# The first up group of each feed-forward: x_hi products cut by token tile, 64 matmuls of 128 columns in place of 32 of 256

## The chip, the cores and the metric

The kernel runs on one core of one Trainium2 chip. The time is the device time of one execution in microseconds: 1775.91 us, the median of 3 runs (1775.62 to 1776.52). One further execution was recorded by the hardware profiler; all rows below are from it. TensorE runs the matmuls, VectorE (DVE in the rows) and ScalarE (ACT) do the elementwise work, GpSimd (POOL) has a small part, and SyncE (SP) issues the weight transfers.

## The reference, cut to what matters

The program is a block with a recurrent mixer and a mixture of experts, and behind it two layers in which a feed-forward, a mixer and another feed-forward follow one another. Each result goes through a layer norm over the tokens' rows. There are 256 tokens of 1024 values, and four feed-forwards, each of this form:

```
def swiglu(x, w_in, w_out):
    gu = x @ w_in
    g, u = gu[..., :D_FF], gu[..., D_FF:]
    return (jax.nn.silu(g) * u) @ w_out

x = layer_norm_2(ALPHA_2 * x + 0.5 * swiglu(x, ffn_w_in[l, 0], ffn_w_out[l, 0]), ln_g[l, 0], ln_b[l, 0])
```

with D_FF = 2816. All of it is in float32.

## The kernel before

Tokens are in two tiles of 128 (`TT = 2`, `P = 128`). A feed-forward works through its 2816 hidden columns in 11 steps of 256 (`FSTEP`). A step has an up group for g, an up group for u, and a down group that adds to the output. Each float32 operand is cut into a high part and a low part of type float32r, and a product is formed as hi·hi + lo·hi + hi·lo, that is, three matmuls for each weight tile of 128x128. `x_hi` and `x_lo` hold the normed input in transposed form, [128 of D, 8 k tiles, 256 tokens]. The weights' parts are in `split_g_hi`, `split_g_lo` and so on; in the third feed-forward the names g and u are exchanged.

In a matmul of an up group the weight tile is the stationary operand (128 columns), and `x_hi` or `x_lo` the moving one, 256 columns for both token tiles. Every matmul instruction is accompanied by a weight load (rows with PEld in them).

The engines run five programs that are written out in order, and wait for one another by semaphores; no planner moves anything. On TensorE a feed-forward's first up group (`up_first`, lines 1230 to 1245) comes right behind the norm's transposes (`norm_pe`, lines 566 to 575). These are: 8 transposes of token tile 0, 8 matmuls of the identity with itself (`keep_warm`, line 564, results unused), then 8 transposes of token tile 1 in two sets of four. Each set waits for `ln_half`, which VectorE raises when half a token tile is normed. ScalarE copies each set of four from PSUM to `x_hi` (line 559) and raises `ln_evac`; VectorE takes the difference to `x_lo` (line 545) and raises `ln_lo`.

`up_first` first makes all products with `x_hi` (2 column tiles m by 8 k tiles by the two weight parts: 32 matmuls of 256 columns), then the 16 with `x_lo`. Its first matmul waits for the third of the norm's four copies (`ln_evac` at 4L+3), the one for k = 4 for the fourth. When it is done it raises `f_mm[0]`; ScalarE waits for that with silu (line 1190) and with the next split of g weights (line 1168). Behind `up_first` come the u group of the same step and then the other steps (`up`, line 1254; `down`, line 1267; `down_last`, line 1283).

Of the kernel before, what the change touches and what calls it, by code (L numbers as in the profile page):

```python
# [14 lines left out]
P = 128  # L15
T = 256
TT = T // P
D = 1024
KT = D // P
# [39 lines left out]
FF, FSTEP = 2816, 256  # L59
# [30 lines left out]
def build(nc, A, out):  # L90
# [4 lines left out]
    with ctx:  # L95
# [3 lines left out]
        def sem(name):  # L99
            return ctx.enter_context(nc.semaphore(name))  # L100
# [10 lines left out]
                  for i, part in enumerate(("hi", "lo"))] for j, kind in enumerate("gud")]  # L111
# [4 lines left out]
        x_hi, x_lo = [nc.alloc_sbuf_tensor_at(f"x_{part}", [P, KT, T], F32R, offset=parts_at + i * KT * T * 4)  # L116
                      for i, part in enumerate(("hi", "lo"))]
# [50 lines left out]
        G = {}  # L168
# [78 lines left out]
        def sync_program(sp):  # L247
# [65 lines left out]
            for t in range(TT):  # L313
                for hf in range(2):
# [27 lines left out]
        at = {n: sem("at_" + n) for n in ("k", "v", "q", "ka", "swap", "sw", "ks", "va", "qa", "s", "bias", "nm", "p", "ds", "sum", "pn", "tr",  # L342
                                          "pt", "o", "yhi", "ylo", "whi", "wlo", "iota", "dist")}
# [800 lines left out]
        def place_of(f, kind, s_):  # L1144

            return slots(f)[0 if kind == 2 and s_ == NSTEP - 1 else kind]

        def up_bank(kind, s_):
            return bank[kind if s_ == 0 else 4 + 2 * (s_ % 2) + kind]
# [75 lines left out]
        def ffn_pe(pe, f, L):  # L1225
            n_split = SPLIT_NORMS.index(L)

            def up_first():

                pe.wait_ge(f_lo[0], NSTEP * f + 1)  # L1230
                w_hi, w_lo = place_of(f, 0, 0)
                for low in range(2):
                    for m in range(2):
                        for k in range(KT):
                            if m == 0 and k % 4 == 0:
                                if low:
                                    pe.wait_ge(G["ln_lo"], 4 * n_split + 2 * (k // 4) + 2)
                                else:
                                    pe.wait_ge(G["ln_evac"], 4 * L + 3 + k // 4)
                            at = slice(k * FSTEP + m * P, k * FSTEP + (m + 1) * P)  # L1240
                            for w, x in ((w_hi, x_lo),) if low else ((w_hi, x_hi), (w_lo, x_hi)):
                                i = nc.tensor.matmul(up_bank(0, 0)[:, m * T:(m + 1) * T], w[:, at], x[:, k, :],  # L1242
                                                     start=(not low and m == 0 and k == 0 and w is w_hi),
                                                     stop=(low == 1 and k == KT - 1), skip_group_check=True)
                i.then_inc(f_mm[0], 1)

            def up(kind, s_, c):

                pe.wait_ge(f_lo[kind], c + 1)
                for m in range(2):  # L1250
                    for k in range(KT):
                        for j, (a, b) in enumerate(pairs):
                            w = place_of(f, kind, s_)[a][:, k * FSTEP + m * P:k * FSTEP + (m + 1) * P]
                            i = nc.tensor.matmul(up_bank(kind, s_)[:, m * T:(m + 1) * T], w, xp_[b][:, k, :],  # L1254
                                                 start=(k == 0 and j == 0), stop=(k == KT - 1 and j == 2))
                i.then_inc(f_mm[kind], 1)

            def down(s_, c, first=False):
                weights = place_of(f, 2, s_)
                pe.wait_ge(f_hlo, c + 1)  # L1260
                pe.wait_ge(f_lo[2], c + 1)
                for t in range(TT):
                    for k in range(2):
                        for j, (a, b) in enumerate(pairs):
                            for hf in range(2):
                                w = weights[b][:, k * D + hf * HALF:k * D + (hf + 1) * HALF]
                                i = nc.tensor.matmul(bank[2 * t + hf][:], hp_[a][:, s_ % 2, k, t * P:(t + 1) * P], w,  # L1267
                                                     start=(first and k == 0 and j == 0), stop=False)
                i.then_inc(f_mm[2], 1)

            def down_last():

                for t in range(TT):
                    for hf in range(2):
                        for s_ in (NSTEP - 2, NSTEP - 1):
                            weights = place_of(f, 2, s_)
                            if t == 0 and hf == 0:
                                pe.wait_ge(f_hlo, NSTEP * f + s_ + 1)
                                pe.wait_ge(f_lo[2], NSTEP * f + s_ + 1)
                            for k in range(2):  # L1280
                                for j, (a, b) in enumerate(pairs):
                                    w = weights[b][:, k * D + hf * HALF:k * D + (hf + 1) * HALF]
                                    i = nc.tensor.matmul(bank[2 * t + hf][:], hp_[a][:, s_ % 2, k, t * P:(t + 1) * P], w,
                                                         start=False, stop=(s_ == NSTEP - 1 and k == 1 and j == 2))
                        i.then_inc(G["ln_in"], 1)

            base = NSTEP * f
            up_first()
            up(1, 0, base)
            for s_ in (1, 2):  # L1290
                up(0, s_, base + s_)
                up(1, s_, base + s_)
                down(s_ - 1, base + s_ - 1, first=(s_ == 1))
            with pe.Fori(0, (NSTEP - 3) // 2 - 1) as it:
                for q in range(2):
                    c = base + 3 + 2 * it + q
                    up(0, 3 + q, c)
                    up(1, 3 + q, c)
                    down(2 + q, c - 1)
            up(0, NSTEP - 2, base + NSTEP - 2)  # L1300
            up(1, NSTEP - 2, base + NSTEP - 2)
            down(NSTEP - 3, base + NSTEP - 3)
            up(0, NSTEP - 1, base + NSTEP - 1)
            up(1, NSTEP - 1, base + NSTEP - 1)
            down_last()
# [685 lines left out]
```

## Time and profile before

| | |
|---|---|
| median of 3 runs | 1775.91 us |
| the profiled execution | 1779.97 us |
| span of its instructions | 1778.3 us |
| TensorE busy | 1643.8 us (92%) |
| VectorE busy | 744.0 us (42%) |
| ScalarE busy | 468.7 us (26%) |
| mean granted TensorE clock | 0.962 |

The profiled execution took 4.06 us longer than the median of the plain runs; 1.67 us of it lie outside the span. A busy share is an average over stages: in the mixture of experts transfers set the pace, in the feed-forwards TensorE does. The matmul rows give a start and a duration that includes the way through the array, so consecutive rows overlap; what a matmul costs in a stream is the distance from start to start.

### The profile page before, as it was taken

The page shows a single profiled execution, that of the slowest core. Times are in us where ns is not written, and L with a number is a line of the kernel's source. Part 1 is how long each engine was busy: PE and PEld are TensorE (multiplying, and loading weights), DVE is VectorE, ACT ScalarE, POOL GpSimd, SP SyncE. Part 2 cuts the span into 40 slices and gives each one's busy share as a digit, 9 for nine tenths or more (in the row PEclk, how much of TensorE's full clock was granted, in tenths as well). Part 3 has the DMA queues.
Part 4 walks back from the last instruction along what each step waited for, and adds up shares of the span by engine and source line. Part 5 has one row for each costly group of instructions (what it writes and reads, how often), then busy time and mean ns, then how long its engine had stood idle before and what let it go on. Part 6 is the DMA issues. An engine that isn't in the chain of part 4 may idle for free.

```text
span 1778.3 us, 21675 instructions
## 1 busy us (share of the span) xinstructions
PE 1643.8 (92%) x9078; PEld 1193.3 (67%) x9078; DVE 744.0 (42%) x1006; ACT 468.7 (26%) x539; POOL 61.6 (3%) x104
## 2 busy tenths in 40 slices
PE   8996899999999997999999589999999996799997
PEld 7744333333333336999884449999899985689997
DVE  1675311111111116545510745444745565655455
ACT  1340100000000003334300214344334434533342
POOL 2000000000000000000100010000000000000000
PEclk9996999999999998999999799999999998899999
DMA  6606299999999999655324127555455212258500
GB/s 199 228 14 270 109 422 422 422 422 422 422 422 422 422 408 340 207 189 189 119 95 142 48 86 270 191 187 189 166 190 185 97 49 95 95 204 294 189 24 25
DMA packets 162702, 395.23 MB, mean 222 GB/s; under 512 B 10914, under 2 KB 111392, under 8 KB 138064
## 3 DMA queue, kind: packets, MB, share of 16 engines
q1 hardware_dynamic: 159904, 385.67, 58.2%
q0 software_dynamic: 2736, 8.68, 1.4%
q8 instruction: 45, 0.74, 0.2%
q14 instruction: 17, 0.14, 0.0%
HBM read 393.28 MB, written 1.05 MB: 222 GB/s over the span
## 4 chain that ended last, share of the span: by engine, by line
PE 67%; DMA 15%; DVE 9%; SPq 4%; issue 3%; ACT 2%; POOL 1%; POOLq 0%; DVEq 0%; ACTq 0%
PE bank L1254 27%; DMA ring<-in_moe_w_dram 14%; PE bank L1267 11%; PE bank L837 5%; PE bank L850 4%; PE bank L1382 3%; PE bank L866 2%; PE bank L653 2%; PE bank L1367 2%; SPq L282 2%; PE bank L1455 2%; SPq L257 2%; PE bank L1242 1%; PE bank L1755 1%; PE bank L600 1%
## 5 line engine op out<-in xcount | busy, mean ns | idle before, releaser
L837 PE MATMUL bank<-ring,arena 128*64 128x512 f32 x1024 | 260.2, 605 | 24.7 <-DMA ring<-in_moe_w_dram 20.7
L837 PEld LDWEIGHTS bank<-ring,arena 128*64 128x64 f32 x1024 | 102.8, 138 | 158.3 <-issue 75.0
L1254 PE MATMUL bank<-x_hi,split_u_hi 128*128 128x256 f32 x688 | 195.0, 283 | 0.0
L1254 PE MATMUL bank<-x_hi,split_u_lo 128*128 128x256 f32 x688 | 194.7, 283 | 0.0
L1254 PE MATMUL bank<-x_lo,split_u_hi 128*128 128x256 f32 x688 | 194.7, 283 | 0.0
L1254 PE MATMUL bank<-x_lo,split_g_hi 128*128 128x256 f32 x656 | 185.6, 283 | 0.0
L1254 PE MATMUL bank<-x_hi,split_g_lo 128*128 128x256 f32 x656 | 185.6, 283 | 0.0
L1254 PE MATMUL bank<-x_hi,split_g_hi 128*128 128x256 f32 x656 | 185.6, 283 | 0.0
L1174 DVE TENSOR_TENSOR split_g_lo<-ring,split_g_hi 128x2048 fp32r<-128x2048 f32 x47 | 107.7, 2293 | 139.6 <-ACT split_g_hi L1168 139.6
L1028 DVE SCALAR_TENSOR_TENSOR arena<-arena,work 128x256 f32<-128x256 f32 x32 | 15.4, 481 | 311.5 <-PE bank L866 311.5
L1174 DVE TENSOR_TENSOR split_u_lo<-ring,split_u_hi 128x2048 fp32r<-128x2048 f32 x45 | 103.2, 2293 | 71.4 <-ACT split_u_hi L1168 71.4
L1254 PEld LDWEIGHTS bank<-x_hi,split_u_hi 128*128 128x128 f32 x688 | 132.0, 192 | 0.6
L1254 PEld LDWEIGHTS bank<-x_lo,split_u_hi 128*128 128x128 f32 x688 | 132.0, 192 | 0.3
L1254 PEld LDWEIGHTS bank<-x_hi,split_u_lo 128*128 128x128 f32 x688 | 132.0, 192 | 0.0
L1254 PEld LDWEIGHTS bank<-x_hi,split_g_hi 128*128 128x128 f32 x656 | 125.8, 192 | 1.1
L1254 PEld LDWEIGHTS bank<-x_lo,split_g_hi 128*128 128x128 f32 x656 | 125.8, 192 | 1.1
L1254 PEld LDWEIGHTS bank<-x_hi,split_g_lo 128*128 128x128 f32 x656 | 125.8, 192 | 0.0
L1174 DVE TENSOR_TENSOR split_d_lo<-ring,split_d_hi 128x2048 fp32r<-128x2048 f32 x40 | 91.7, 2292 | 69.7 <-ACT split_d_hi L1168 69.7
L850 PE MATMUL bank<-ring,arena 128*64 128x512 f32 x512 | 116.9, 598 | 0.0
L1168 ACT ACTIVATE split_d_hi<-ring 128x2048 fp32r<-128x2048 f32 x40 | 76.5, 1913 | 83.3 <-PE bank L1267 83.3
L1081 ACT ACTIVATE arena<-bank 64x512 f32<-64x512 f32 x32 | 18.9, 590 | 288.5 <-PE bank L837 288.5
L1168 ACT ACTIVATE split_g_hi<-ring 128x2048 fp32r<-128x2048 f32 x47 | 89.5, 1904 | 0.1
(331 smaller groups left out, 2388.3 us busy)
## 6 DMA issues: line engine op xcount, KB each, us to landing
ring<-in_moe_w_dram SPq DMA_DIRECT2D x192, 1024.0 KB, 12.1
ring<-in_ffn_w_in_dram SPq DMA_DIRECT2D x88, 1024.0 KB, 5.2
ring<-in_ffn_w_out_dram SPq DMA_DIRECT2D x44, 1024.0 KB, 5.0
ring<-in_ml_w_in_dram SPq DMA_DIRECT2D x12, 1024.0 KB, 5.0
ring<-in_rec_w_in_dram SPq DMA_DIRECT2D x10, 1024.0 KB, 11.6
ring<-in_at_w_in_dram SPq DMA_DIRECT2D x6, 1024.0 KB, 5.0
ring<-in_rec_w_out_dram SPq DMA_DIRECT2D x5, 1024.0 KB, 13.8
gb_row<-in_ln_g_dram POOLq DMA_DIRECT2D x8, 512.0 KB, 7.3
```

The source lines that it names most:

```text
L257: sp.dma_start(wri[k0 - row:k1 - row, gate, :, col:col + j1 - j0], blocks[m, k0 - m * BW:k1 - m * BW, :, j0 - m * BW:j1 - m * BW]).then_in ...
L282: sp.dma_start(dst, src).then_inc(landed[n], 16)
L653: i = nc.tensor.matmul(bank[2 * t + hf][:], gelu[:, 2 * g + b, t * P:(t + 1) * P], w[:, b, hf * HALF:(hf + 1) * HALF], start=(g == 0 and b ...
L837: i = nc.tensor.matmul(bank[4 + p][64 * j:64 * j + 64, :], xe[p][:, k, :], unit_view(n, 4)[:, k % 4, :], start=(k == 0), stop=(k == KT - 1))
L850: i = nc.tensor.matmul(bank[6][64 * j:64 * j + 64, :], hT_e[p][:, k, :], unit_view(n, 2)[:, k % 2, j * HALF:(j + 1) * HALF], start=(k == 0 ...
L866: i = nc.tensor.matmul(bank[2 * t + j][:], pick_e[p][64 * j:64 * j + 64, t * P:(t + 1) * P], y_e[p][64 * j:64 * j + 64, :], start=first, s ...
L1168: nc.scalar.activation(place_of(f, kind, s_)[0][:], unit(n), ACT.Copy).then_inc(f_hi[kind], 1)
L1174: nc.vector.tensor_tensor(lo[:], unit(n), hi[:].bitcast(F32), ALU.subtract) \
L1254: i = nc.tensor.matmul(up_bank(kind, s_)[:, m * T:(m + 1) * T], w, xp_[b][:, k, :], start=(k == 0 and j == 0), stop=(k == KT - 1 and j == 2))
L1267: i = nc.tensor.matmul(bank[2 * t + hf][:], hp_[a][:, s_ % 2, k, t * P:(t + 1) * P], w, start=(first and k == 0 and j == 0), stop=False)
L1367: i = nc.tensor.matmul(bank[banks[h // 2]][:, (h % 2) * T:(h % 2) * T + T], w, xT[:, k, :], start=(k == 0), stop=(k == KT - 1))
L1382: i = nc.tensor.matmul(bank[banks[2 * hf + t]][:], xT[:, k, t * P:(t + 1) * P], w, start=(k == 0), stop=(k == KT - 1))
```

## The change

The loop over the x_hi products is cut by token tile: first, for token tile 0, all 8 k tiles and both weight parts for both m (32 matmuls of 128 columns), then the same for token tile 1. The first waits are now for the norm's first and second copy (token tile 0), and those of token tile 1 for the third and fourth. The 16 matmuls with `x_lo` follow, 256 columns each, as they were. All go to the same columns of the same bank. Nothing is moved on the other engines.

```
-                for low in range(2):
+                for t in range(TT):
                     for m in range(2):
                         for k in range(KT):
                             if m == 0 and k % 4 == 0:
-                                if low:
-                                    pe.wait_ge(G["ln_lo"], 4 * n_split + 2 * (k // 4) + 2)
-                                else:
-                                    pe.wait_ge(G["ln_evac"], 4 * L + 3 + k // 4)
+                                pe.wait_ge(G["ln_evac"], 4 * L + 2 * t + k // 4 + 1)
                             at = slice(k * FSTEP + m * P, k * FSTEP + (m + 1) * P)
-                            for w, x in ((w_hi, x_lo),) if low else ((w_hi, x_hi), (w_lo, x_hi)):
-                                i = nc.tensor.matmul(up_bank(0, 0)[:, m * T:(m + 1) * T], w[:, at], x[:, k, :],
-                                                     start=(not low and m == 0 and k == 0 and w is w_hi),
-                                                     stop=(low == 1 and k == KT - 1), skip_group_check=True)
+                            for w in (w_hi, w_lo):
+                                nc.tensor.matmul(up_bank(0, 0)[:, m * T + t * P:m * T + (t + 1) * P], w[:, at],
+                                                 x_hi[:, k, t * P:(t + 1) * P],
+                                                 start=(t == 0 and m == 0 and k == 0 and w is w_hi), stop=False,
+                                                 skip_group_check=True)
+                for m in range(2):
+                    for k in range(KT):
+                        if m == 0 and k % 4 == 0:
+                            pe.wait_ge(G["ln_lo"], 4 * n_split + 2 * (k // 4) + 2)
+                        i = nc.tensor.matmul(up_bank(0, 0)[:, m * T:(m + 1) * T],
+                                             w_hi[:, k * FSTEP + m * P:k * FSTEP + (m + 1) * P], x_lo[:, k, :],
+                                             start=False, stop=(k == KT - 1), skip_group_check=True)
                 i.then_inc(f_mm[0], 1)
```

On TensorE, before, from the identity products in front of the first feed-forward to the first matmul of its u group; the two sizes are those of the output, 128 partitions by the moving columns, and the brackets name the semaphores waited for:

```order
L564 MATMUL bank<-ident 128x128 x8
L572 MATMUL bank<-ident,x_tok 128x128 [waits ln_half]
L572 MATMUL bank<-ident,x_tok 128x128 x3
L572 MATMUL bank<-ident,x_tok 128x128 [waits ln_half]
L572 MATMUL bank<-ident,x_tok 128x128 x3
L1242 MATMUL bank<-x_hi,split_g_hi 128x256 [waits ln_evac,ffn_lo_g]
L1242 MATMUL bank<-x_hi,split_g_lo 128x256
...
L1242 MATMUL bank<-x_hi,split_g_hi 128x256 [waits ln_evac]
...
L1242 MATMUL bank<-x_lo,split_g_hi 128x256 [waits ln_lo]
...
L1254 MATMUL bank<-x_hi,split_u_hi 128x256 [waits ffn_lo_u]
```

The same place now, where the products have the line 1239 and those with `x_lo` the line 1247:

```order
L572 MATMUL bank<-ident,x_tok 128x128 [waits ln_half]
L572 MATMUL bank<-ident,x_tok 128x128 x3
L1239 MATMUL bank<-x_hi,split_g_hi 128x128 [waits ln_evac,ffn_lo_g]
L1239 MATMUL bank<-x_hi,split_g_lo 128x128
...
L1239 MATMUL bank<-x_hi,split_g_hi 128x128 [waits ln_evac]
...
L1239 MATMUL bank<-x_hi,split_g_lo 128x128
L1247 MATMUL bank<-x_lo,split_g_hi 128x256 [waits ln_lo]
L1247 MATMUL bank<-x_lo,split_g_hi 128x256 x3
...
L1259 MATMUL bank<-x_hi,split_u_hi 128x256 [waits ffn_lo_u]
```

The x_hi products have become twice as many and half as wide, and four of them wait for `ln_evac` instead of two; their place is still behind the last set of transposes of token tile 1.

## Rows read from the trace of the kernel before

**Rows 1.** Chain of waits in order of time: start us, us, what.
```profile
691.95 5.75 PE bank L1242 x48
697.70 17.43 PE bank L1254 x144
...
1258.87 7.25 PE bank L1242 x48
```

**Rows 2.** Timeline of TensorE: start us, us, operation, shape, count, [idle before].
```profile
691.30 0.66 PE L572 MATMUL bank<-ident,x_tok 128*128 128x128 f32 x4 [0.79 <-DVE x_tok L522]
691.71 0.36 PE L1242 MATMUL bank<-x_hi,split_g_hi 128*128 128x256 f32 x1
...
692.73 0.29 PE L1242 MATMUL bank<-x_hi,split_g_hi 128*128 128x256 f32 x1
...
695.62 2.08 PE L1242 MATMUL bank<-x_lo,split_g_hi 128*128 128x256 f32 x16
697.54 0.28 PE L1254 MATMUL bank<-x_hi,split_u_hi 128*128 128x256 f32 x1
```

**Rows 3.** Timeline of ScalarE at the same place.
```profile
690.54 0.60 ACT L559 ACTIVATE x_hi<-bank 128x512 fp32r<-128x512 f32 x1 [3.76 <-PE bank L572]
691.99 0.60 ACT L559 ACTIVATE x_hi<-bank 128x512 fp32r<-128x512 f32 x1 [0.85 <-PE bank L572]
```

**Rows 4.** Group of line 1242: shapes, count | busy us, mean ns | idle before.
```profile
L1242 PE MATMUL bank<-x_hi,split_g_hi 128*128 128x256 f32 x48 | 13.1, 308 | 0.0
```

**Rows 5.** Timeline of TensorE's weight loads in the mLSTM stage, four-column matmuls.
```profile
909.93 0.30 PEld L1396 LDWEIGHTS bank<-ml_small,ones 128*128 128x128 f32 x2
...
910.83 0.73 PEld L1367 LDWEIGHTS bank<-xT,ring 128*128 128x128 f32 x4
```

**Rows 6.** Stretches: us, busy us and count of PE, PEld, DVE, ACT, POOL, granted clock.
```profile
909.50:911.00 1.50, 1.50 (x15) 1.47 (x14) 0.00 (x0) 1.18 (x2) 0.00 (x0) 1.00 0.06 19
...
691.70:695.60 3.90, 3.90 (x35) 3.90 (x34) 3.11 (x5) 2.40 (x2) 0.94 (x2) 1.00 1.07 369
...
887.20:894.20 7.00, 7.00 (x33) 7.00 (x34) 0.00 (x0) 1.24 (x1) 0.00 (x0) 0.50 0.01 2
...
1580.60:1583.40 2.80, 2.80 (x15) 2.80 (x14) 1.70 (x3) 2.41 (x3) 0.67 (x2) 0.50 1.11 351
```

**Rows 7.** Instructions of one line: duration in ns min/median/max, first and last start, shape.
```profile
L1394 PEld LDWEIGHTS bank<-ml_small,lower x4: 192/192/192, 910.2 to 910.7; 128*128 128x128 f32 x4
L1242 PEld LDWEIGHTS bank<-x_lo,split_g_hi x48: 192/192/192, 695.5 to 1587.5; 128*128 128x128 f32 x48
```

**Rows 8.** Timeline of TensorE, third and fourth feed-forward's first up group.
```profile
1258.62 0.36 PE L1242 MATMUL bank<-x_hi,split_u_hi 128*128 128x256 f32 x1
...
1259.34 0.42 PE L1242 MATMUL bank<-x_hi,split_u_lo 128*128 128x256 f32 x1
...
1262.55 0.33 PE L1242 MATMUL bank<-x_hi,split_u_hi 128*128 128x256 f32 x1
...
1264.03 2.08 PE L1242 MATMUL bank<-x_lo,split_u_hi 128*128 128x256 f32 x16
...
1580.59 0.56 PE L1242 MATMUL bank<-x_hi,split_g_hi 128*128 128x256 f32 x1
...
1585.78 2.08 PE L1242 MATMUL bank<-x_lo,split_g_hi 128*128 128x256 f32 x16
```

**Rows 9.** Timeline of VectorE behind the first norm.
```profile
691.16 2.48 DVE L545 TENSOR_TENSOR x_lo<-bank,x_hi 128x512 fp32r<-128x512 f32 x4
694.42 2.29 DVE L1174 TENSOR_TENSOR split_u_lo<-ring,split_u_hi 128x2048 fp32r<-128x2048 f32 x1 [0.79 <-ACT split_u_hi L1168]
```

**Rows 10.** Timeline of TensorE, 8 float32 identity products (two rows each).
```profile
1058.66 1.95 PE L564 MATMUL bank<-ident 128*128 128x128 f32 x16
```

**Rows 11.** Chain of waits, float32 matmuls of 16 columns.
```profile
887.20 7.01 PE bank L1356 x32
```

**Rows 12.** Waits of TensorE: us in total, times, longest.
```profile
PE bank L572 <- DVE x_tok L522: 24.1, 16, 7.5
```

## Prediction

> **What bounds the kernel now.** I read the chain of waits first, in order of time. In each feed-forward it lies on TensorE alone, from the last transposes of the norm through the 48 matmuls of the first up group into the u group and the steps behind it, without a gap of another engine [rows 1]. The first up group takes 5.75 us there in the first feed-forward and 7.25 in the third. So whatever is added to this group moves the end of the feed-forward by the same amount, and whatever is saved in front of it would be gained.
>
> Second, the timeline of TensorE at the head of the first feed-forward shows whether there is anything to save [rows 2]. The last four transposes start at 691.30 and the first x_hi product at 691.71, 0.41 us later, which is four transposes at the 0.11 us apart that such transposes have; there is no idle mark on the product's row. The copy that it waits for began at 690.54 and took 0.60, so it was there at 691.14, 0.57 us early [rows 3]. The fourth copy ends at 691.99 + 0.60 = 692.59, and the product that needs it (k = 4, the ninth) starts at 692.73 [rows 2, 3]. TensorE never stands at the waits that the change relaxes. The wait that does cost, 0.79 us, is in front of the last transposes of token tile 1, for VectorE's norm [rows 2].
>
> Third, the price of one matmul is read from start to start. The 16 products of 256 columns from 695.62 to 697.54 are 1.92/16 = 0.120 us apart; the 32 with x_hi take 695.62 - 691.71 = 3.91 us, 32 x 0.120 and 0.07 at the start [rows 2].
>
> **The change part by part.**
>
> *Waits.* The first products now wait for copies that are older still. Saved: nothing, since the old waits were over 0.57 and 0.14 us before they mattered. In program order the products of token tile 0 stand behind the last transposes, as before, so they can't fill the 0.79 us in front of those. The same holds in the other feed-forwards: line 1242 has no idle time before any of its rows [rows 4]. The third and fourth copies are now needed 32 products later, so there is no new stall either.
>
> *Removed:* 32 matmuls of 256 columns, 3.84 us at 0.120.
>
> *Added:* 64 of 128 columns, each with its own weight load of 128 columns. The trace has no float32r matmul of 128 columns, so I bound it. From below: if only streamed columns counted, half of 0.120, 0.060 us. From above: the float32 identity products of 128 columns, 8 in 1.95 us, 0.244 each; they go through the array in two rows per product [rows 10]. The nearest row is neither. In the mLSTM stage eight rows of matmuls with four moving columns have their weight loads from 909.93 to 910.83, that is 0.1125 us from load to load, at a granted clock of 1.00 [rows 5, 6]. With four columns there is next to nothing to stream; what is left is the weight load. It is float32, but its load lasts 192 ns, the same as that of the float32r products here [rows 7]. So a load of 128 columns takes 0.1125 to 0.120 us whatever streams, the 256-column products are just wide enough to cover it, and a 128-column product is not. I take 0.116, the middle of the two rows.
>
> In the first feed-forward the clock is at 1.00 [rows 6], and I take the second as the first: 64 x 0.116 = 7.42, less 3.84: +3.58 us each (3.36 at 0.1125, 3.84 at 0.120).
>
> In the third, the clock falls to its lower level (1.2 GHz) soon after the start: 15 products from 1259.34 to 1262.55 are 0.214 apart, and the 32 take 1264.03 - 1258.62 = 5.41 us [rows 8]. The load is no faster there: 32 rows of 16-column matmuls at a clock of 0.50 are 7.01/32 = 0.219 apart [rows 6, 11]. If the lower level lasts as long, 5.5 products pass in the 0.72 us before it, 3.21/0.216 = 14.9 in it, and 43.6 x 0.116 = 5.06 behind it: 0.72 + 3.21 + 5.06 = 8.99, so +3.58. In the fourth the level holds from the start at 1580.59 to about 1583.4: 13 products in it, 51 behind it at 5.9, 8.8 in all against 1585.78 - 1580.59 = 5.19: +3.6 [rows 6, 8].
>
> *x_lo and what follows.* The 16 products are unchanged; x_lo is complete at 691.16 + 2.48 = 693.64, long before. The u group's weights are split at 694.42 + 2.29 = 696.71 against a start of 697.54 [rows 2, 9]; now it starts later, so they are early by more. Silu and the next split of g on ScalarE wait for the group's end and shift with it, as does the u group that has to cover them. No transfer is waited for in the feed-forwards, so an earlier weight buys nothing back.
>
> Sum: 3 x 3.58 + 3.6 = +14.3 us (13.5 to 15.2 by the two prices). Against the profiled execution: 1779.97 + 14.3 = 1794.3; the plain runs are 4.06 us below it, so 1775.9 + 14.3 = 1790.2 us.
>
> **The rivals.**
>
> *The load hides (A).* If a float32r load is really shorter than the rows suggest, and at 256 columns it is the stream that sets 0.120, the pitch goes to 0.060: 64 x 0.060 = 3.84, no difference, 1775.9. For it: I have no float32r row in which the load alone sets the pace. Against it: equal load durations [rows 7]. The Trainium skill (TensorE: Matmul & The Clock Gate, Back-to-back issue gap) gives 81 ns for a stream of load and matmul pairs at 128 columns; as an estimate that would be 64 x 0.081 - 3.84 = +1.34 a feed-forward, 1781.3 us. The same page (Weight-path perf modes) says that a faster weight load is on for 128 weights unless the type is FP32, and doesn't say how float32r counts; the 192 ns of both types speak against it here.
>
> *The clock (B).* In the stretch of 16-column matmuls TensorE is busy in the rows for all of 7.00 us, yet the granted clock stays at 0.50 to its end [rows 6]. So rows that are mostly weight load need not lift the clock. The 128-column products stream half as much as the old ones. If that is not enough, the lower level lasts through all 64 in the third and fourth: 64 x 0.219 = 14.0, +8.6 and +8.8, and some 1.5 more each for the 16 x_lo products at 0.213; with 3.58 for the first two, +27.6: 1803.5. If the first two fall to it as well, some 10 each, it is near +40. For it is that row; against it that 16 columns are an eighth of 128.
>
> *Two passes (C).* If a narrow float32r matmul is handled like a float32 one, 64 x 0.244 = 15.6, less 3.84: +11.8 each, +47, 1823. Against it: only one row per float32r product at 256 columns.
>
> *The other side (D).* If TensorE could start a product whose wait is over ahead of transposes that still wait, token tile 0's products would fill the gaps in front of the second tile's transposes. In front of the last set of the first feed-forward the gap is 0.79 us [rows 2]. All 16 such waits of the program's norms come to 24.1, the longest to 7.5 [rows 12], so the others are (24.1 - 7.5)/15 = 1.1 on average, and two for each feed-forward make some 9. With A's pitch the time would be about 1767. It decides only if the products leave their place in program order. Against it: the transposes that wait now have other work behind them, and the products start only behind the last of them.
>
> **How the numbers follow.** The forecast (load-bound, clock as now) gets 0.65, A 0.12, B 0.14, C 0.07, D 0.02. A measurement of this kernel can tell about 0.2% (3.6 us) from no change. Faster: D and a little of A, 0.03. Same: most of A, 0.08. Slower: the rest, 0.89. The range from 1781 to 1808 leaves out most of A and D below (0.12), C and the worst of B above (0.09).
>
> **What would show it.** In the changed profile line 1239 has 256 rows, in each feed-forward 64, 0.112 to 0.120 us apart at full clock, with the weight loads equally far apart and no idle mark; the distance from the first of them to the first x_lo product is some 7.5 us in the first two and some 9 in the last two; everything behind is as long as before. It is wrong if the pitch is near 0.060 (A) or 0.244 (C), if the clock is at 0.50 in stretches where it was 1.00 (B), or if a row of line 1239 starts ahead of the last transposes (D).

## The result

The changed kernel takes 1797.66 us (median of 6 runs) against 1776.07 of the kernel before: the ratio is 1.0143 (95% interval 1.0091 to 1.0194), slower, as forecast, and 7.5 us above the forecast of 1790.2. The six runs lie far apart, from 1789.04 to 1814.26 us, where those of before lie within 0.9 us. The profiled execution is the one of 1789.04, against 1779.97 for the profile of before.

The chain of waits of the changed kernel, in order of time (start us, us, what), at the first, second and fourth feed-forward:

```profile
691.30 7.10 PE bank L1239 x64
698.40 1.96 PE bank L1247 x16
700.35 17.42 PE bank L1259 x144
...
1067.34 7.10 PE bank L1239 x64
...
1587.86 7.10 PE bank L1239 x64
```

They answer to [rows 1]: 48 matmuls in 5.75 us before, now 64 in 7.10 and 16 in 1.96, 9.06 together. What follows (17.42 us for 144 matmuls, 17.43 before) is as long as it was. From the last transposes on the chain is still TensorE's alone, so each feed-forward ends later by what its first group has grown.

The timeline of TensorE at the head of the first feed-forward, which answers to [rows 2]:

```profile
690.65 0.66 PE L572 MATMUL bank<-ident,x_tok 128*128 128x128 f32 x4 [0.79 <-DVE x_tok L522]
691.06 0.30 PE L1239 MATMUL bank<-x_hi,split_g_hi 128*128 128x128 f32 x1
691.20 0.27 PE L1239 MATMUL bank<-x_hi,split_g_lo 128*128 128x128 f32 x1
691.31 0.28 PE L1239 MATMUL bank<-x_hi,split_g_hi 128*128 128x128 f32 x1
...
698.24 2.12 PE L1247 MATMUL bank<-x_lo,split_g_hi 128*128 128x256 f32 x16
700.19 0.28 PE L1259 MATMUL bank<-x_hi,split_u_hi 128*128 128x256 f32 x1
```

The gap of 0.79 us in front of the last transposes is still there, and the first product starts 0.41 us after them, as before. From the second product at 691.20 to the first x_lo product at 698.24 are 63 products: 0.112 us each, against 0.120 for one of twice the columns.

The loads and the clock, first the loads' durations (min/median/max in ns, first and last start), which answer to [rows 7]:

```profile
L1239 PEld LDWEIGHTS bank<-x_hi,split_g_hi x96: 190/192/193, 691.0 to 1594.5; 128*128 128x128 f32 x96
```

then the stretches of the four passes over x_hi (us; busy us and count of PE, PEld, DVE, ACT and POOL; granted clock; DMA share; GB/s):

```profile
691.10:698.20 7.10, 7.10 (x66) 7.10 (x65) 4.18 (x5) 2.40 (x2) 0.89 (x2) 1.00 1.05 380
1067.10:1074.20 7.10, 7.10 (x67) 7.10 (x65) 4.22 (x5) 3.69 (x3) 0.93 (x2) 1.00 1.05 390
1265.00:1272.20 7.20, 7.20 (x68) 7.20 (x65) 4.20 (x5) 2.40 (x2) 0.91 (x2) 1.00 0.57 167
1587.60:1594.80 7.20, 7.20 (x68) 7.20 (x66) 4.23 (x5) 3.68 (x3) 0.94 (x2) 1.00 1.08 374
```

In this execution the clock stays at 1.00 (2.4 GHz) through all four passes, also in the third and fourth, where the profile of before shows 0.50 for a part of the pass [rows 6, 8]. The four times 64 x 0.111 - 3.84 = +3.27 make +13.1 us on 1776.07, 1789.2: the profiled execution is the change without any loss by the clock. What the other runs have on top of it is the question of the experiments.

### The profile page after: what moved, and what is told of

It is laid out like the page before. It is cut to its first block, busy times and chain, and to the rows that moved or that the text cites. A ratio compares the mean times of both kernels' runs of the same rounds, so it can differ in the third digit from the quotient of the medians.

```text
span 1787.3 us, 21931 instructions
## 1 busy us (share of the span) xinstructions
PE 1653.1 (92%) x9206; PEld 1203.2 (67%) x9206; DVE 743.8 (42%) x1006; ACT 468.3 (26%) x539; POOL 61.5 (3%) x104
## 4 chain that ended last, share of the span: by engine, by line
PE 67%; DMA 15%; DVE 9%; SPq 4%; issue 3%; ACT 2%; POOL 1%; POOLq 0%; DVEq 0%; ACTq 0%
PE bank L1259 27%; DMA ring<-in_moe_w_dram 14%; PE bank L1272 11%; PE bank L837 5%; PE bank L850 4%; PE bank L1387 3%; PE bank L866 2%; PE bank L653 2%; PE bank L1372 2%; PE bank L1239 2%; PE bank L1460 2%; SPq L282 2%; SPq L257 2%; PE bank L1760 1%; PE bank L600 1%
```

## The experiments

Theory 1 is the forecast's: a narrow product costs its weight load. Theory 2 is rival B in a sharper form: at the head of a feed-forward the clock sometimes falls, and the narrow products don't lift it again.

**Again: the changed kernel once more.** No edit.

> The changed kernel once more, for its spread. Theory 1 (weight load alone sets the pace of a 128-column product, 0.111 us apart): 64 x 0.111 - 3.84 = +3.27 us per feed-forward, 1776.1 + 13.1 = 1789.2 in an execution whose clock stays up. Theory 2 beside it (the clock): where the clock falls to its lower level at a first up group, the halved stream does not lift it again, and the 64 + 16 matmuls run at that level: 64 x (0.219 - 0.111) + 16 x 0.094 = +8.4 us for each feed-forward hit. Then the times lie at about 1789, 1797.6, 1806 and 1814 and nowhere between, and the mean clock falls with them. Rival: something else varies (transfers, other stages): times between these, or with an unchanged clock.

Measured: 1790.47, 1795.83, and four from 1813.66 to 1814.88 us; the median is 1814.09 (ratio 1.0189, 1.0148 to 1.0229). The trace is that of 1795.83. Its chain of waits:

```profile
690.08 7.10 PE bank L1239 x64
...
1264.08 7.10 PE bank L1239 x64
1271.18 1.95 PE bank L1247 x16
...
1587.18 13.55 PE bank L1239 x64
1600.73 3.00 PE bank L1247 x16
```

and the stretches at its fourth feed-forward (columns as above):

```profile
1586.90:1600.50 13.60, 13.60 (x66) 13.60 (x65) 3.89 (x4) 3.68 (x3) 0.51 (x1) 0.50 1.07 371
1600.50:1603.50 3.00, 3.00 (x18) 3.00 (x18) 0.00 (x0) 0.00 (x0) 0.00 (x0) 0.59 1.09 373
```

Three groups are as in the profile above; the fourth runs at the lower level (0.50, 1.2 GHz) for all of its 64 narrow products, 0.212 us each, and the clock comes back only during the x_lo products of 256 columns. That costs 6.45 + 1.04 = 7.5 us, where 8.4 was expected, and 1789.0 + 7.5 = 1796.5 is where the second cluster lies. A transfer or another stage isn't needed for it. Below, such a group is called a hit. No execution lies near 1806, where two hits were expected.

**Wide: as many loads, full streams.**

```
-                                pe.wait_ge(G["ln_evac"], 4 * L + 2 * t + k // 4 + 1)
+                                pe.wait_ge(G["ln_evac"], 4 * L + 3 + k // 4)
...
-                                nc.tensor.matmul(up_bank(0, 0)[:, m * T + t * P:m * T + (t + 1) * P], w[:, at],
-                                                 x_hi[:, k, t * P:(t + 1) * P],
+                                nc.tensor.matmul((up_bank(0, 0), bank[2])[t][:, m * T:(m + 1) * T], w[:, at],
+                                                 x_hi[:, k, :],
...
```

> 64 x_hi matmuls with 64 weight loads as in the change, but each streams all 256 columns: the first 32 are those of the kernel before, the other 32 repeat them into an unused bank. Theory 1: 0.120 apart, 32 x 0.120 = +3.84 per feed-forward, 1776.1 + 15.4 = 1791.5. Theory 2 (few streamed columns keep the clock down): with full streams the clock recovers as in the kernel before, so all runs lie within about 1 us of each other. Rival to 2 (the falls come from more matmuls or a later phase, not from narrow ones): runs spread by 8 us steps as in the changed kernel.

Measured: 1794.45 us (1793.35 to 1795.20, four runs), ratio 1.0102 (1.0087 to 1.0116). The waits are those of the kernel before again. Its x_hi products stream twice the columns of the change, and it is faster than 12 of the 14 executions of it. Its chain of waits:

```profile
691.83 7.67 PE bank L1239 x64
...
1068.18 7.67 PE bank L1239 x64
...
1266.59 9.16 PE bank L1239 x64
...
1592.16 8.71 PE bank L1239 x64
```

7.67/64 = 0.120 each. In the third group the clock fell here too, and came back within the group; two of its stretches:

```profile
1266.30:1270.00 3.70, 3.70 (x21) 3.70 (x20) 2.91 (x5) 2.40 (x2) 0.98 (x2) 0.56 0.65 198
1270.00:1275.50 5.50, 5.50 (x48) 5.50 (x47) 1.35 (x1) 0.00 (x0) 0.00 (x0) 0.99 0.68 232
```

The fall costs 9.16 - 7.67 = 1.5 us where full streams follow it, as in the kernel before [rows 1], and 7.5 where narrow ones do. So it isn't the number of matmuls or of loads alone that keeps the clock down; their number is the same here. The time is 3 us over the expectation; 2.5 of them are the falls in the third and fourth group (1.5 and 8.71 - 7.67 = 1.0), which most runs of the kernel before, at 1776, seem to be without.

**Third: the change in one feed-forward alone.**

```
-                for t in range(TT):
+                if f == 2:
+                    for t in range(TT):
...
+                else:
+                    for low in range(2):
...
```

> The change in the third feed-forward alone, the other three as before. Theory 1: +3.27, 1779.4. Theory 2: two values, 1779.4 and 8.4 more, 1787.8, according to whether the clock falls at this place; none higher. Rival (the cost is spread over the program, or comes from one particular feed-forward): no change, or more than 1788.

Measured: 1778.83, 1779.45 and 1780.66, and five from 1788.72 to 1792.24 (ratio of all 1.0064, 1.0043 to 1.0084). There are two clusters, as expected, but the upper one is higher than expected: all five lie above 1788, and 1.6 to 5.1 us above the lower three's mean of 1779.65 and the 7.5 us of the fourth group above. By the recorded expectation that speaks for its rival, so a trace of the upper cluster was taken.

**Third once more, for a trace of its slower level.** The same kernel.

> The kernel with the change in the third feed-forward alone once more, for a trace of its slower level (its times were 1778.8 to 1780.7 three times and 1788.7 to 1792.2 five times). Theory 2: at the slower level the 64 products are 0.214 apart, 13.7 us, the 16 x_lo products take some 3.4 at first and the u group starts at the lower level; all else is as before. Rival: the extra 10 us lie in another stage.

Measured: 1789.97 us. The timeline of TensorE at its third feed-forward:

```profile
1256.08 0.66 PE L572 MATMUL bank<-ident,x_tok 128*128 128x128 f32 x4 [1.73 <-DVE x_tok L522]
1257.52 0.66 PE L572 MATMUL bank<-ident,x_tok 128*128 128x128 f32 x4 [0.79 <-DVE x_tok L522]
1257.94 0.31 PE L1240 MATMUL bank<-x_hi,split_u_hi 128*128 128x128 f32 x1
...
1258.53 0.27 PE L1240 MATMUL bank<-x_hi,split_u_lo 128*128 128x128 f32 x1
1258.64 0.32 PE L1240 MATMUL bank<-x_hi,split_u_hi 128*128 128x128 f32 x1
1258.75 0.42 PE L1240 MATMUL bank<-x_hi,split_u_lo 128*128 128x128 f32 x1
```

and the stretches behind it:

```profile
1259.80:1273.30 13.50, 13.50 (x65) 13.50 (x65) 2.35 (x2) 0.81 (x1) 0.00 (x0) 0.50 0.41 142
1273.30:1277.00 3.70, 3.70 (x24) 3.70 (x23) 0.00 (x0) 2.32 (x2) 0.00 (x0) 0.66 0.00 0
```

The products start at full clock; the clock falls 0.7 us later, behind gaps of 1.73 and 0.79 us in front of the last two sets of transposes, and stays at 0.50 through the rest of the 64 and on into the u group. In the chain of waits the 64 take 12.94 us instead of 7.10 and the 16 of x_lo 3.52 instead of 1.96: +7.4. The group behind takes 17.97 instead of the 17.41 in the trace of the lower cluster, +0.6. The rest lies elsewhere: the first group of the attention stage takes 7.05 instead of 5.75, the fourth feed-forward's first 6.75 instead of 5.75. These are falls that full streams soon end. Together that is +10.3, the whole distance from 1779.65 to 1789.97.

The gaps don't decide it alone. The trace of the lower cluster (1780.66 us) has the same ones at the same place, and its clock stays up; two rows of its timeline, and one of its chain of waits:

```profile
1258.00 0.66 PE L572 MATMUL bank<-ident,x_tok 128*128 128x128 f32 x4 [1.77 <-DVE x_tok L522]
1259.45 0.66 PE L572 MATMUL bank<-ident,x_tok 128*128 128x128 f32 x4 [0.80 <-DVE x_tok L522]
...
1260.11 7.10 PE bank L1240 x64
```

**Narrow: half the columns again.** Of each token tile only the first 64 tokens are multiplied with x_hi.

```
-                                nc.tensor.matmul(up_bank(0, 0)[:, m * T + t * P:m * T + (t + 1) * P], w[:, at],
-                                                 x_hi[:, k, t * P:(t + 1) * P],
+                                nc.tensor.matmul(up_bank(0, 0)[:, m * T + t * P:m * T + t * P + 64], w[:, at],
+                                                 x_hi[:, k, t * P:t * P + 64],
```

> 64 x_hi matmuls of 64 columns: of each token tile only the first 64 tokens are multiplied with x_hi, half of these products is left out. Theory 1: the pace is still the load's, 0.111 apart, so 1789.2 where the clock stays up, though a quarter of the columns of the kernel before is streamed per load. Rival (the pace at 128 columns has a part in the columns): under 0.09 apart, 64 x 0.09 - 3.84 = +1.9 each, 1783.8 or less. Theory 2: with still fewer columns the clock is down in more feed-forwards, up to 1789.2 + 4 x 8.4 = 1822.8.

Measured: 1821.51 us (1820.70 to 1823.92), ratio 1.0254 (1.0239 to 1.0269). With half the streaming of the change it is slower than all executions of it. The timeline of TensorE in its first feed-forward:

```profile
693.86 0.28 PE L1239 MATMUL bank<-x_hi,split_g_hi 128*128 128x64 f32 x1
693.97 0.28 PE L1239 MATMUL bank<-x_hi,split_g_lo 128*128 128x64 f32 x1
...
695.75 0.28 PE L1239 MATMUL bank<-x_hi,split_g_lo 128*128 128x64 f32 x1
695.87 0.31 PE L1239 MATMUL bank<-x_hi,split_g_hi 128*128 128x64 f32 x1
695.99 0.40 PE L1239 MATMUL bank<-x_hi,split_g_lo 128*128 128x64 f32 x1
696.20 0.40 PE L1239 MATMUL bank<-x_hi,split_g_hi 128*128 128x64 f32 x1
```

and two stretches:

```profile
693.90:695.80 1.90, 1.90 (x20) 1.90 (x18) 1.88 (x4) 1.66 (x2) 0.89 (x2) 1.00 1.01 388
696.00:705.50 9.50, 9.50 (x47) 9.50 (x46) 2.29 (x1) 0.54 (x1) 0.00 (x0) 0.50 1.07 376
```

Two things are to be seen. At a clock of 1.00 the products of 64 columns are (695.75 - 693.86)/17 = 0.111 us apart, no closer than those of 128, in float32r: from 64 to 128 the columns have no part in the pace. And here the clock falls in the midst of the stream, at 695.9, with the products back to back; after that they are 0.21 apart. That the narrower products brought it down is not shown by this: the trace has gaps of 1.45 and 0.79 us in front of the last transposes too, and the fall in third_look also came in the midst of the products. All four groups end at the lower level in this trace (11.67, 12.71, 13.49 and 13.49 us in the chain), and all four runs lie near the 1822.8 that four hits were worth.

**Hold: the change, with the gaps in front of the transposes filled.** More of the identity products whose results nobody uses.

```
-                keep_warm(pe, WARM[t])
+                keep_warm(pe, WARM[t] + ({3: 5, 4: 6, 6: 4}.get(L, 0) if t else 0))
                 for k in range(KT):
+                    if t and k == 4 and L in (1, 3, 4, 6):
+                        keep_warm(pe, 3)
```

> The change, with more of the unused identity products in the gaps in front of token tile 1's transposes: 5, 6 and 4 in the second to fourth feed-forward (0.244 us each, gaps of 1.58, 1.77 and 1.21 us), and 3 in each of the four gaps of 0.79 us. Theory 2 (the clock falls in these gaps, and the narrow products then don't lift it, though they hold it where it is high): no fall at the first up group, all executions at 1776.0 + 13.1 = 1789.1 within about 2 us. Rival (the narrow products themselves bring it down): the times spread from 1789 to 1815 as in the changed kernel.

Measured: 1788.67 us, five runs from 1787.54 to 1790.80; ratio 1.0069 (1.0055 to 1.0082). The clusters at 1797 and 1814 are gone, and what is left is theory 1's price: 1776.8 (the kernel before, measured beside it) + 13.1 = 1789.9. The timeline at its third feed-forward:

```profile
1259.07 3.29 PE L564 MATMUL bank<-ident 128*128 128x128 f32 x28
1262.79 0.66 PE L574 MATMUL bank<-ident,x_tok 128*128 128x128 f32 x4 [0.43 <-DVE x_tok L522]
1263.28 0.83 PE L564 MATMUL bank<-ident 128*128 128x128 f32 x6
1264.23 0.66 PE L574 MATMUL bank<-ident,x_tok 128*128 128x128 f32 x4
1264.65 0.30 PE L1241 MATMUL bank<-x_hi,split_u_hi 128*128 128x128 f32 x1
```

Nothing behind the transposes is changed; only what TensorE did in the 4 us before the first product is. So the spread comes from there; which part of it decides whether the clock falls stays open.

**Hold in the kernel before.** The same edit.

> The same extra identity products in the kernel before. Theory 2: a fall costs little there, since the products of 256 columns lift the clock again (7.25 and 6.93 us against 5.75 in the profile of before), so 0 to 1.5 us per feed-forward hit are gained: 1773.5 to 1776. Rival (the extra products get in the way of the transposes): slower than 1776 by up to 1 us.

Measured: 1775.94 us (1773.55 to 1778.72, 11 runs) against 1776.81; ratio 0.9993 (0.9984 to 1.0002). At most 0.16% is gained, and the interval includes no gain: a fall is cheap where full streams follow (1.5 us in the third group of the profile of before).

**Fill: the cut by token tile in the place where it could pay.** In the second to fourth feed-forward token tile 0's products go ahead of token tile 1's transposes, in place of the identity products.

```
             for t in range(TT):
-                keep_warm(pe, WARM[t])
+                if t and L in (3, 4, 6):
+                    up_first_tile(pe, (0, 3, 4, 6).index(L), L, 0)
+                else:
+                    keep_warm(pe, WARM[t])
...
-                for t in range(TT):
+                for t in range(TT) if f == 0 else (1,):
+                    up_first_tile(pe, f, L, t)
```

> The cut by token tile used to fill the gap: in the second to fourth feed-forward the 32 products of token tile 0 stand ahead of token tile 1's transposes, in place of the 8 identity products; the first feed-forward is as in the change. Theory 1 with the clock up: 32 x 0.111 = 3.55 behind the last transposes instead of 3.91, so -0.36 each, and +3.3 in the first: 1776.0 + 3.3 - 1.1 = 1778.2. Theory 2: less is streamed ahead of the gaps than with the identity products, so the clock falls more often; a feed-forward hit has 32 x 0.214 + 16 x 0.213 = 10.3 us behind the transposes instead of 5.8, +4.4, and up to 3.3 more where the first 32 run at the lower level too: 1778 to 1801. Rival: 1789, if the place makes no difference.

Measured: 1779.77 us (1777.09 to 1780.67, 11 runs) against 1776.81, ratio 1.0013 (1.0004 to 1.0022). The chain of waits at its four feed-forwards:

```profile
692.17 7.10 PE bank L1237 x64
...
1069.06 3.63 PE bank L1237 x32
1072.70 1.96 PE bank L1254 x16
...
1263.47 3.58 PE bank L1237 x32
...
1577.86 3.76 PE bank L1237 x32
...
1582.86 3.76 PE bank L1237 x32
```

Moved there, the first half of the loads costs nothing in the second and third feed-forward; it lies beside the norm's work on VectorE. In the fourth the chain goes through both halves: from the first transposes (1576.48) to the first u product (1588.41) pass 11.93 us, against 11.71 in the trace of hold_before. The first feed-forward, still as in the change, accounts for the 3 us. Theory 2's part of the expectation, more falls of the clock and 4.4 us or more for each hit, didn't come: all 11 runs lie within 3.6 us. In its trace the gap in front of the last transposes of the third is 0.41 us, where the changed kernel has 1.77 and 0.79; so this agrees with hold.

**Fill, with the first feed-forward as before.** And 3, 1 and 1 identity products in the gaps left over.

```
+                if f == 0:
+                    for low in range(2):
...
+                    if t and k == 4 and L in (1, 3, 4):
+                        keep_warm(pe, 3 if L == 1 else 1)
```

> The place of the kernel 'fill' with the first feed-forward as in the kernel before, and a few unused identity products in the gaps that are left in front of the last transposes (3 in the first feed-forward, 1 in the second and third). Theory 1: fill's 1779.8 less the 64 narrow products' +3.3 of the first feed-forward: 1776.5, and up to 1 us less where a fall of the clock is avoided: 1775.5 to 1776.5, against 1776.8 of the kernel before in the same job, which is hardly to be told from no change. Rival: the cut still costs in the other three, 1778 or more.

Measured: 1775.57 us (1773.77 to 1777.34, 11 runs) against 1776.37; ratio 0.9993 (0.9984 to 1.0002). No version was found that is faster than the kernel before beyond its interval.

**The changed kernel twice more,** for a trace of its cluster at 1814.

> The changed kernel once more, for a trace of one of its executions at about 1814 us. Theory 2: at 1814 three of the four first up groups run at the lower level for all of their 64 products (13.6 us each instead of 7.1) and most of their 16 x_lo products; at 1797 one does, at 1789 none. Rival: the steps at 1814 are two longer ones, in which the lower level lasts far into the u group, or lie in another stage.

> As look2: number of first up groups at the lower level = (time - 1789) / 8.4, so 3 at 1814, 1 at 1797, 0 at 1789.

Measured: 1795.85 and 1796.58 us, both with 13.55 us in the fourth group and 7.10 in the other three. One hit at 1796, as expected; but an execution at 1814 was not caught. That it is three hits is worked out, not seen: at 7.5 us each (again) they come to 1811.5, at (1821.5 - 1789)/4 = 8.1 (narrow) to 1813.4. The mean granted clock of the executions fits it: 0.964 at 1789 and 1790, 0.960 or 0.961 with one hit, 0.950 to 0.952 at 1813 to 1815.

## Why the prediction was right, and where it was short

- *TensorE bounds the feed-forwards, and the relaxed waits save nothing:* right. The first product starts 0.41 us behind the last transposes in both profiles, and the chain behind the group is unchanged.
- *A 128-column product costs its load:* right in kind and nearly in size. 0.111 to 0.112 us, where I took 0.116, the middle of 0.1125 and 0.120; the four-column float32 row [rows 5] was the right one to take alone. +3.27 us per feed-forward instead of +3.58. Narrow shows that it is not the columns: half of them cost the same 0.111. So A falls; 0.060 was not seen. That the floor is the load, and not a cost that each matmul has, is argued: no run has loads of fewer columns in such a stream. For the load speaks that its rows follow its columns in the profile of before, a median of 137 ns for 64 (line 837) and 192 for 128. The Trainium skill (TensorE: Matmul & The Clock Gate, Back-to-back issue gap) gives 81 ns for a stream of load and matmul pairs at 128 columns, without naming a type; that was not seen here either. By the LDWEIGHTS section of the same page of the Trainium skill a load of 128 columns is, as an estimate, 128/1.2 = 107 ns; the measured 111 at full clock is near it.
- *The clock in the third and fourth feed-forward:* the step that failed. I took the lower level to last as long as in the profile of before and be left behind in the midst of the group, at +3.6 us. No traced execution showed that. Either the clock doesn't fall and the group costs +3.27, or it falls and the narrow products don't lift it: 12.94 to 13.55 us for the 64, and +7.4 to 8 more. By the prediction's own sign (0.50 where it was 1.00) such a group is B's. I had set the forecast and B beside each other as cases of which one holds for the kernel; they hold by turns, from execution to execution, and by feed-forward. Of 14 executions of the changed kernel 2 lie at 1789 to 1790.5, 6 at 1795.8 to 1797.8, 6 at 1813.0 to 1814.9. The median of 1797.66 is theory 1's 1789 and one hit. So that it came out within the range, and only 7.5 us off, was in part luck: the six at 1813 or more lie outside the range, and so does the median of again, 1814.09.
- *C* (two passes, 0.244) and *D* (products ahead of the transposes): not seen, as the pitch of 0.112 and the order of the rows show. Fill is what D would have been with the program order changed, and it gains back nearly all of what the change costs in those three feed-forwards, no more.
- *Open:* the trace of an execution at 1814, why none lies at two hits, and why the fall comes in some executions and not in others behind the same gaps.

## What to carry to other kernels

Before a matmul is cut along its moving columns, look for a row in the profile whose moving side is next to nothing: its distance from start to start shows what a matmul with its weight load costs at the least. Here it was 0.1125 us; streams cut to 128 and 64 columns came to 0.111, and 256 float32r columns, at 0.120, were just wide enough to cover it. Cut streams had a second price here, which shows only in the spread of many runs: where the clock fell behind a gap, they left it at the lower level, and full streams lifted it. A cut by tile can win back its price if the freed work also moves in program order, to a place where the engine waits; here that came out level with the kernel before (best).

## What was not expected of the hardware

Streams that are equally busy in the rows came out at different granted clocks; in all that follows TensorE is busy without a gap in the rows. Products of 256 columns brought the clock back from 0.50 within the group (wide, and [rows 8]). Products of 128 held 1.00 for 7.1 us in most traced groups and lost it after 0.7 us in one (third_look); once at 0.50 they stayed there, for up to 13.6 us. Products of 64 lost 1.00 after 2 us and stayed at 0.50 (narrow). At 0.50 all three are 0.21 us apart. For the return to 1.00 the width is the difference between again and wide; for the fall no run shows that it is the width, since gaps stand in front of all of them.
